# ScalarE's order in the experts' loop, and the PSUM banks and one copy's engine in a chunked recurrence

## The edit

In the experts' loop ScalarE does `turned` ahead of `stage_up`, in both halves of a pair. In the recurrence the score products of chunks 0 to 3 go to the rings n, p, f, p (banks 6-7, 0-1, 4-5, 0-1) in place of f, n, p, f; the waits of TensorE follow (on `n_out` at chunk 0, on `t5_out` at chunk 2, and level 0 of triangle group g on six or eight drained products, not on eight). The right sides of chunks 0 and 1 become a kind of their own, `RA`, which ScalarE copies to `RH`; those of chunks 2 and 3 stay `R`, copied by VectorE. `places`, unchanged, is `"a": 0..5, "b": 6, 7, "p": [0, 1], "ry": [2], "us": [3], "f": [4, 5], "n": [6, 7]`.

```diff
--- before.py
+++ after.py
@@ -146,10 +146,10 @@
             add("bkT", "p")
             add("bon", "ry")
         elif kind == "scores":
-            add("sc", "fnpf"[step[2]])
-            add("sc", "fnpf"[step[2]])
-        elif kind in ("R", "U", "Y", "dS"):
-            add(kind, "ry" if kind in ("R", "Y") else "us")
+            add("sc", "npfp"[step[2]])
+            add("sc", "npfp"[step[2]])
+        elif kind in ("RA", "R", "U", "Y", "dS"):
+            add(kind, "ry" if kind in ("RA", "R", "Y") else "us")
         elif kind == "g":
             add("g", "t")
         elif kind == "yT":
@@ -173,7 +173,7 @@
         walk = []
         if 1 <= c <= KC:
             for j in range(NB):
-                walk += [[("R", c - 1, j)], [("U", c - 1, j)],
+                walk += [[(("RA", "R")[j // 2], c - 1, j)], [("U", c - 1, j)],
                          [("Y", c - 1, j)] + ([("dS", c - 1, j)] if j < NB - 1 else [])]
         norm = [(k, c - 2) for k in ("mean", "square", "variance", "rstd", "no step", "output") if c >= 2]
         ahead = [[(k, c + 1) for k in ks] for ks in (("cumulate",), ("centre",), ("exponents",), ("exponents2", "scale"),
@@ -226,13 +226,13 @@
     "xT": ("xTa", "xTv"), "mod": ("vec", "mod"), "mixer_in": ("q", "s1", "s2", "s3", "s4", "s5", "s6", "s7"),
     "attention": ("score", "pT", "oT"), "gating": ("swT", "mix", "sT"),
     "rwkv_in": ("wl", "al", "gl", "k1", "zw", "za", "nrm"),
-    "triangles": ("bkT", "bon", "sc"), "walk": ("R", "U", "Y", "dS"), "rwkv_out": ("g", "yT"),
+    "triangles": ("bkT", "bon", "sc"), "walk": ("RA", "R", "U", "Y", "dS"), "rwkv_out": ("g", "yT"),
     "route": ("rank", "list"), "logit": ("lbias", "logit"), "xr": ("xr",), "y": ("y",), "gate": ("gate",), "o": ("o",)}
 EMPTIED_TOGETHER = {
     "mod_dve": ("vec", "mod"), "xT_act": ("xTa",), "xT_dve": ("xTv",), "mixer_in_act": ("s1",),
     "mixer_in_dve": ("q", "s7", "s2", "s5", "s3", "s6", "s4"), "mixer_act": ("pT", "oT", "swT", "sT"), "mixer_dve": ("score",), "mix_dve": ("mix",), "o_dve": ("o",),
     "rwkv_in_act": ("wl", "al", "gl", "zw", "za"), "rwkv_in_dve": ("k1", "nrm"),
-    "scan_act": ("bkT", "U", "Y"), "scan_dve": ("bon", "sc", "R", "dS"),
+    "scan_act": ("bkT", "RA", "U", "Y"), "scan_dve": ("bon", "sc", "R", "dS"),
     "y_dve": ("g", "y"), "gate_act": ("yT", "gate"), "logit_dve": ("lbias", "logit"), "xr_dve": ("xr",), "route_dve": ("rank", "list")}
 
 
@@ -1175,15 +1175,15 @@
                 def pair(at, k, first=False, final=False):
 
                     silu(0, at(2))
+                    turned(1, at(3))
                     if not final:
                         ahead = expert(k + 2)
                         stage_up(0, ahead)
-                    turned(1, at(3))
                     stage_down(1, expert(k + 1), None if first else at(0))
                     silu(1, at(4))
                     if not final:
+                        turned(0, at(5))
                         stage_up(1, expert(k + 3))
-                        turned(0, at(5))
                         stage_down(0, ahead, at(2))
 
                 act.wait_ge(sem("rest_out"), 16)
@@ -1226,7 +1226,7 @@
                     act.wait_ge(sem("knorm"), 2 * c + 1)
                     nc.scalar.activation(RN, RN, ACT.Exp, scale=-0.5).then_inc(sem("knorm"), 1)
 
-                n_sc = {k: 0 for k in ("U", "Y")}
+                n_sc = {k: 0 for k in ("RA", "U", "Y")}
 
                 def scan_step(step):
                     kind = step[0]
@@ -1271,6 +1271,13 @@
                             act.wait_ge(sem("t_full"), TI(c, g, lv))
                             nc.scalar.copy(TF[c % 2][0:HH, :, 2 * g:2 * g + 2, HH:P], TB[g][0:HH]
                                            ).then_inc(sem("t5_out"), 1)
+                    elif kind == "RA":
+                        _, c, j = step
+                        n = n_sc["RA"]
+                        n_sc["RA"] += 1
+                        if NB * c + j:
+                            act.wait_ge(*full("U", NB * c + j))
+                        copy(RH[:, :, :].rearrange("p h d -> p (h d)"), "RA", n, bank("RA", n)[:, 0:P])
                     elif kind == "U":
                         _, c, j = step
                         n = n_sc["U"]
@@ -1890,8 +1897,7 @@
                         _, c, j = step
                         n = nxt("R")
                         v.wait_ge(*full("R", n + 1))
-                        if n:
-                            v.wait_ge(*full("U", n))
+                        v.wait_ge(*full("U", NB * c + j))
                         nc.vector.tensor_copy(RH[:, :, :].rearrange("p h d -> p (h d)"), bank("R", n)[:, 0:P]
                                               ).then_inc(drained["R"], 1)
                     elif kind == "dS":
@@ -2393,7 +2399,7 @@
                         out = open_bank(pe, "nrm", c - 1)
                         pe.wait_ge(sem("ksq"), c)
                         mm(out, blk[:, :], SQ, start=True, stop=True).then_inc(filled["nrm"], 1)
-                num = {k: 0 for k in ("sc", "R", "U", "Y", "dS")}
+                num = {k: 0 for k in ("sc", "RA", "R", "U", "Y", "dS")}
 
                 def nxt(kind):
                     num[kind] += 1
@@ -2422,9 +2428,9 @@
                         at = slice(c * S + j * P, c * S + (j + 1) * P)
                         outs = [open_bank(pe, "sc", nxt("sc")) for h in range(2)]
                         if c and j == 0:
+                            pe.wait_ge(sem("n_out"), LN(c - 1, 1, LEVELS - 2))
+                        if c and j == 2:
                             pe.wait_ge(sem("t5_out"), 2 * c)
-                        if c and j == 1:
-                            pe.wait_ge(sem("n_out"), LN(c - 1, 1, LEVELS - 2))
                         for m in range(2):
                             for h in range(2):
                                 lo = slice(h * HD, (h + 1) * HD)
@@ -2448,7 +2454,7 @@
                         two = (2 * g, 2 * g + 1)
                         if lv == 0:
                             pe.wait_ge(sem("n_out"), LN(c, g, -1))
-                            pe.wait_ge(*free("sc", 2 * NB * (c + 1)))
+                            pe.wait_ge(*free("sc", 2 * NB * c + 6 + 2 * g))
                         else:
                             pe.wait_ge(sem("n_out"), LN(c, g, lv - 1))
                             if lv == LEVELS - 1:
@@ -2526,7 +2532,7 @@
                         at = slice(j * P, (j + 1) * P)
                         out = open_bank(pe, kind, n)
                         cols = [slice(0, HD), slice(HD, P)]
-                        if kind == "R":
+                        if kind in ("RA", "R"):
                             if not j:
                                 pe.wait_ge(*free("sc", 2 * NB * (c + 1)))
                             for h in range(2):
@@ -2535,9 +2541,9 @@
                             if j:
                                 pe.wait_ge(*free("dS", 3 * c + j))
                                 last = mm(out[:, 0:P], KK[:, c, at], ST[:, j % 2, :], start=False, stop=True)
-                            last.then_inc(filled["R"], 1)
+                            last.then_inc(filled[kind], 1)
                         elif kind == "U":
-                            pe.wait_ge(*free("R", NB * c + j + 1))
+                            pe.wait_ge(*free(("RA", "R")[j // 2], 2 * c + j % 2 + 1))
                             pe.wait_ge(sem("t5_out"), 2 * (c + 1))
                             for h in range(2):
                                 last = mm(out[:, cols[h]], TF[c % 2][:, h, j, :], RH[:, h, :], start=True, stop=True)
```

## What the kernel has to compute

```python
def _moe(h, router_w, router_b, w1, w3, w2):
    ...
    for e in range(N_EXPERTS):
        hid = jax.nn.silu(t @ w1[e]) * (t @ w3[e])
        y = y + gates[:, e:e + 1] * (hid @ w2[e])

def _wkv7(r, w_log, k, v, a, b):        # 16 heads of 64, 512 steps
    ...
    def step(state, inp):
        r_t, w_t, k_t, v_t, a_t, b_t = inp
        sa = jnp.einsum('bhvk,bhk->bhv', state, a_t)
        state = (state * w_t[:, :, None, :] + sa[..., None] * b_t[:, :, None, :]
                 + v_t[..., None] * k_t[:, :, None, :])
        return state, jnp.einsum('bhvk,bhk->bhv', state, r_t)
```

## Where the time went without the edit

| | |
|---|---|
| time, median of 3 | 1430.07 us (1423.83 to 1433.38) |
| the profiled execution, its time / its span | 1427.0 us / 1425.3 us |
| TensorE matmul busy | 1236.0 us (87%) |
| VectorE busy | 843.4 us (59%) |
| ScalarE busy | 472.6 us (33%) |
| DMA | 234.77 MB, mean 165 GB/s |
| granted TensorE clock, mean | 0.947 |

### Profiler output for the unedited kernel

The page is one execution under the profiler, slowest core; times in us unless marked ns, Lnnn a source line. Parts: engine busy times, 40 slices in busy tenths (PEclk is TensorE's granted clock), DMA queues, the critical chain, the costliest instruction groups (busy, mean ns, idle before and its releaser), DMA issues.

```text
span 1425.3 us, 24782 instructions
## 1 busy us (share of the span) xinstructions
PE 1236.0 (87%) x9304; PEld 827.8 (58%) x9304; DVE 843.4 (59%) x1632; ACT 472.6 (33%) x958; POOL 322.1 (23%) x388
## 2 busy tenths in 40 slices
PE   2989999999688889799999699999999996888880
PEld 2578867747344444585844588888886453444440
DVE  5578574665355554878336667777765235566554
ACT  4000136002355551101048544444432003555541
POOL 0000038000232323100002423444433001233323
PEclk9899899898899999899999799999999997999995
DMA  9678565556997964321110000000003209989925
GB/s 366 206 256 291 186 226 208 193 191 233 322 322 275 360 232 148 133 73 47 59 59 0 31 3 2 21 2 3 2 2 119 89 2 338 340 316 339 338 60 198
DMA packets 125163, 234.77 MB, mean 165 GB/s; under 512 B 9376, under 2 KB 77168, under 8 KB 125072
## 3 DMA queue, kind: packets, MB, share of 16 engines
q1 hardware_dynamic: 114144, 199.89, 40.3%
q0 software_dynamic: 10752, 33.56, 6.8%
q10 hardware_dynamic: 176, 0.05, 0.0%
HBM read 210.42 MB, written 23.07 MB: 164 GB/s over the span
## 4 chain that ended last, share of the span: by engine, by line
PE 66%; DVE 10%; ACT 7%; DMA 6%; issue 5%; ACTq 2%; SPq 2%; POOL 1%; POOLq 0%; DVEq 0%
PE PS L2136 14%; PE PS L2281 12%; PE PS L2102 8%; PE PS L2057 5%; ACT arena L1166 3%; ACT WR L1150 2%; PE PS L2431 2%; PE PS L2480 2%; PE PS L2462 2%; PE PS L2030 2%; DMA xn_rows<-arena 2%; ACTq L1141 2%; PE PS L2368 2%; DMA arena<-in_ada_w 2%; SPq L732 2%
## 5 line engine op out<-in xcount | busy, mean ns | idle before, releaser
L2281 PE MATMUL PS<-WR,arena 128*64 128x256 f32 x1536 | 181.6, 390 | 45.9 <-ACT arena L1166 45.9
L2281 PEld LDWEIGHTS PS<-WR,arena 128*64 128x64 f32 x1536 | 108.5, 140 | 106.4 <-ACT arena L1166 55.0
L2136 PE MATMUL PS<-WR,arena 128*128 128x256 f32 x480 | 111.6, 393 | 4.3 <-DVE arena L1781 4.2
L2102 PE MATMUL PS<-WR,arena 128*128 128x512 f32 x256 | 114.0, 602 | 0.0
L2136 PEld LDWEIGHTS PS<-WR,arena 128*128 128x128 f32 x480 | 94.1, 198 | 20.3 <-DVE arena L1781 3.4
L1360 DVE SCALAR_TENSOR_TENSOR arena<-arena,cact 128x1024 f32<-128x1024 f32 x77 | 99.0, 1286 | 11.6 <-DMA arena<-in_ada_w 6.0
L917 POOL DMA_DIRECT2D expert_rows<-arena x96 | 51.8, 539 | 193.5 <-DVE arena L1644 189.9
L2299 PE MATMUL PS<-W,arena 128*64 128x512 f32 x384 | 92.9, 604 | 0.9 <-DVE arena L1636 0.9
L1610 DVE COPY WR<-arena 128x2560 f32 x48 | 71.9, 1499 | 32.2 <-issue 30.6
L1150 ACT COPY WR<-arena 128x1536 f32 x48 | 70.7, 1472 | 53.1 <-issue 51.9
L2057 PE MATMUL PS<-arena,WR 128*128 128x512 f32 x192 | 85.5, 601 | 1.1 <-DVE arena L1447 1.1
(11 more groups left out here) (370 smaller groups left out, 2262.7 us busy)
## 6 DMA issues: line engine op xcount, KB each, us to landing
arena<-in_moe_w SPq DMA_DIRECT2D x96, 1024.0 KB
arena<-in_ada_w SPq DMA_DIRECT2D x82, 512.0 KB, 4.8
expert_rows<-arena POOLq DMA_DIRECT2D x96, 128.0 KB, 5.3
WR<-in_rwkv_w_rkv SPq DMA_DIRECT2D x6, 2048.0 KB, 7.7
WR<-in_mix_w_in SPq DMA_DIRECT2D x5, 2048.0 KB, 10.1
WR<-in_mix_w_out SPq DMA_DIRECT2D x2, 2048.0 KB, 7.9
expert_rows<-arena SPq DMA_DIRECT2D x1, 4096.0 KB, 14.1
xn_rows<-arena SPq DMA_DIRECT2D x2, 2048.0 KB, 14.0
```

The lines of the kernel that those rows point to most:

```text
L2102: last = mm(out, HT[:, c, b * P:(b + 1) * P], WR[:, (first_tile + half) % 2, c, :], start=(c == 0), stop=(c == KC - 1))
L2136: last = mm(out[:, n * 256:n * 256 + 256], left, right, start=(c == 0), stop=(c == 3))
L2281: last = mm(PS[rows2[h], 2 + n, 0:2 * P].rearrange("p (m f) -> p m f", m=2), XgT[:, n, c, :], w[:, :, c, cols(h)], start=(c == 0), stop=(c ...
```

## A guess before measuring

TensorE was taken to set the pace of the experts' loop, with weight loads as second bound. 1430 - 32 (loops) - 4 (recurrence) = 1394 us, range 1381 to 1412.

## Measured

Faster: a run takes 3.5% less time than it did.

The changed kernel takes 1377.88 us (median of 4 runs, 1375.57 to 1382.67); the kernel before took 1427.53 us in the runs beside it. The ratio is 0.9653, 95% interval 0.9606 to 0.9700: 49.65 us less. The direction was right.

A forecast was written before the change was run, and what follows sets the result against it.

The forecast's parts named there:

- 46 items x 0.83 us of gap = 38 us: Experts' loop: scaling put ahead of the weight copy removes TensorE's gap before the up products nearly whole, 38 us.
- The ceiling of 47.5 us over 46 items: Experts' loop: idle time of 47.5 us over 46 items, taken as the most the new order could give.
- 6 us off for weights that come late: Experts' loop: DMA share 0.94 at 330 GB/s, weights cannot come much faster; 6 us taken off the gain.
- 32 us from the loops: Experts' loops: gain left from 38 us of gaps after 6 us for late weights.
- 4 us from the recurrence: Recurrence: ScalarE's two copies of the right side avoid VectorE's 1.02 us masked copies, given 4 us.
- The way to no gain: Loops keep pace as weights saturate DMA; fourth score product waits 8 us over eight blocks: 1438 us; slower by over 1%: 0.03.

## Review

### Why the prediction was right in its mechanism and too small in its sum

The main cause of the measured 49.65 us is the order of ScalarE's work in the experts' loop. The scaling of the next rows, which TensorE needs for its next products, stood behind a weight copy of 1.47 us that nobody needed yet. With that order alone changed the kernel took 1385.72 us against 1425.67, 40.0 us less. With the order kept and the copy cut by 0.43 us, an item became 0.43 us shorter. The prediction named this mechanism, and the new limit too: TensorE's own work, without a gap.

What failed are sizes. The forecast took 36 us off: 32 in the experts' loops (38 of gaps less 6 for late weights) and 4 in the recurrence. The two profiled executions differ by 51.5 us: 41.2 in the loops, 8.2 in the recurrence, 2.7 between them. The term that was furthest off is the recurrence, worth twice what was put down; in the loops the allowance for late weights was too large by 3 us and the gaps too small by 2, and some 3 us came from the clock, which the sum had no term for. The forecast also started from 1430 us; the kernel before took 1427.53 in the runs beside the changed one, 2.5 us of the distance between 1394 and 1377.88.

The steps, one by one:

- *46 items x 0.83 us of gap = 38 us.* Too small a unit, and two items too many. The 0.83 us are the time from the recorded end of the transposition of the hidden rows to the start of the up products. Without the wait these start 0.26 us after that transposition's start, before its recorded end of 0.33 us. What an item gives back is the difference of start to start, 7.24 - 6.32 = 0.92 us. Of the 46 waits the first of each loop stays (1.39 us in the changed kernel), so 44 could go: 44 x 0.92 = 40.5 us. The ceiling of 47.5 us over 46 items was misread: that row is of the second loop alone and adds the waits of TensorE's weight loads (26.0 us) to those of its matmuls (21.5). Over both loops the matmuls had waited 45.9 us, 46 times; that the two sums are alike is chance.
- *6 us off for weights that come late.* Twice too much. The step took a DMA share of 0.94 at 330 GB/s for a rate that could hardly rise. In the changed kernel the stretch of 1200 to 1300 us moved 378 GB/s at a share of 1.07 (the last two numbers), and the kernel before had itself reached 378 for a few microseconds (second line, from its own windows):

```profile
1200.00:1300.00 100.00, 100.00 (x716) 51.45 (x712) 68.95 (x143) 61.70 (x111) 37.48 (x63) 1.00 1.07 378
```

```profile
1219.60:1225.00 5.40, 5.37 (x33) 3.09 (x34) 0.79 (x2) 0.91 (x1) 0.23 (x1) 0.68 1.03 378
```

  The traffic grew by 15%, as the pace did (7.24 to 6.32 us): it had followed the loop and not set its pace. How far above some 380 GB/s it can go no run shows. Layer 1 never waited for weights in its steady state. Layer 0 did once, which cost 5.9 us, and with half the bytes loaded that wait was gone. The kernel before had lost 2.8 us in that loop too, in items of up to 7.93 us whose copy, and with it the scaling, started late; only one of them shows a wait for a landing. Those went with the new order, so the net loss was about 3 us. By the Trainium skill (HBM Reference, Specifications (TRN2)) a core that streams alone gets well above its share of about 358 GB/s, near 425. The 378 GB/s here lie between the two.
- *32 us from the loops.* They gave 41.2 us in the profiled pair (17.2 + 24.0): 40.5 - 5.9 + 2.8 from the two steps above, 3.3 from the clock, and 0.5 in the loops' first items. The 3.3 are two groups of up products at the start of the second loop that took 5.28 and 5.36 us instead of 3.67 in the kernel before, at a granted clock of 0.69 and 0.68. No experiment ties this to the order, and it varied between executions: with the order alone changed the first of these groups was long again (5.41 us), and with half the loads the changed kernel's first item of that loop took 8.34 us against 5.64.
- *4 us from the recurrence.* It gave 8.2, the largest miss of a term. The prediction had the right idle times of TensorE before it, 5.8 us before the products of the solution (U) and 4.6 before the first level of the inversion, 10.4 us in all, and gave 4 with no sum behind it. With the right sides alone moved to ScalarE the first went to 0.0 and a block from 35.73 to 35.16 us; with the banks alone the second went to 1.4 and a block to 35.46; with both a block takes 34.77. Six blocks gave some 0.95 us each, 5.7 us; the first gave 0.2, and the last one with its walk 2.3 (50.6 to 48.3 us). In the timeline of the kernel before, VectorE's copy of the right side (L1895) stands behind a masked copy (L1870):

```profile
1006.03 0.66 PE L2533 MATMUL PS<-arena,WR 128*128 128x64 f32 x4
...
1007.15 1.01 DVE L1870 COPY_PREDICATED WR<-W,PS 128x768 f32<-128x768 int32 x1
1008.05 0.27 DVE L1895 COPY LO<-PS 128x128 f32<-128x128 f32 x1
...
1008.43 0.63 PE L2543 MATMUL PS<-LO,arena 128*128 128x64 f32 x4 [0.67 <-issue]
```

  and in the changed kernel ScalarE copies (L1207) beside it, 0.76 us behind the start of the right side's products instead of 2.02:

```profile
984.60 0.66 PE L2539 MATMUL PS<-arena,WR 128*128 128x64 f32 x4
...
985.36 0.28 ACT L1207 ACTIVATE LO<-PS 128x128 f32<-128x128 f32 x1 [1.79 <-PE PS L2539]
...
985.72 1.03 DVE L1877 COPY_PREDICATED WR<-W,PS 128x768 f32<-128x768 int32 x1
986.25 0.66 PE L2549 MATMUL PS<-LO,arena 128*128 128x64 f32 x4
```

- *The way to no gain: loads keep the loop's pace and the fourth score product waits for its banks.* Neither happened. Half the loads left the pace at 6.32 us, and with the banks alone changed a block was 0.27 us shorter and the fourth score product no later behind the third (3.10 us in each kernel).

By the Trainium skill (PSUM — Partial Sum Buffer, Engine vs sequencer instructions) the queues of ScalarE and VectorE are "strict FIFO". The traces agree at three places: the scaling behind the weight copy, the right side behind the masked copy, and ScalarE's silu and scaling behind a copy whose weights had not landed for 7.23 us.

The terms add up so: 41.2 us of loops, 8.2 of recurrence and 2.7 between them, of which 1.6 are clock, less 0.6 in the other parts, make the 51.5 us of the profiled pair. In that pair some 5 us thus hang on where the low clock falls. That part was not tested by itself, and how much of the 49.65 us between the medians it makes is not known.

### What to carry to other kernels

On an engine that works in order, put first what the busiest engine waits for next, and copies that are needed a few microseconds later behind it. What this gives is the difference from start to start of the waiting instruction with and without the wait, not the idle time printed before it. Here a high DMA share during a loop was no ceiling as long as nothing waited for a landing: look for waits on landings first, and only then take time off. Count as a gain only the waits that the change removes, and add up the small idle times before the products that it touches: here they were worth twice the guess.

### What the runs showed of the hardware that was not expected

Over 1200 to 1300 us the DMA engines moved 330 GB/s at a share of 0.94 while the loop asked for no more, and 378 at 1.07 once it did; a share of 0.94 did not mark the limit. One item whose up products were late by 4.2 us was followed by products that took 5.36 us instead of 3.67, at a granted clock of 0.72 over 484 to 490 us, so a wait for weights cost 5.9 us in all.
